# Six groups of modulation rows move from norm, heads and attention stages into dense stages of a two-block transformer kernel

### What is the reference?

```python
def second_block(x, c, ctx, c_ctx, ada_w, ada_b, ...):
    for l in range(2):
        mod   = silu(c)     @ ada_w[l] + ada_b[l]     # 1024 -> 6144
        mod_c = silu(c_ctx) @ ada_w[l] + ada_b[l]
        sh1, sc1, g1, sh2, sc2, g2 = split(mod, 6)
        h = rmsnorm(x, norm_mix_g[l]) * (1 + sc1) + sh1
        x = x + g1 * mixer(h)
        h2 = rmsnorm(x, norm_ffn_g[l]) * (1 + sc2) + sh2
        x = x + g2 * moe(h2)
        ...                                            # ctx likewise, with mod_c
```

### What was edited?

The six groups get other hosts, all of them dense stages: (0,0) in `l1` (56 pieces), (0,1) in `l3` (16 pieces), (0,2) in `l5` (16), (1,0) in `lg` (20), (1,1) in `le` (24, six token tiles), (1,2) in `lf` (16, six token tiles). Loads and stores of a group are issued by Pool instead of SyncE, the matmuls stand ahead of eight chosen pieces, the rows without a scale are still copied by ScalarE, and those with one are made on VectorE in one instruction from PSUM. A dense stage with a guest has seven accumulator banks in place of eight.

```diff
-def norm_phase(..., columns=None, side=None):
+def norm_phase(..., columns=None):
...
-def linear_phase(nc, name, parts, loads=(), RING=6, RAW=6, ahead=None, clear=None):
-    BANKS = 8
+def linear_phase(nc, name, parts, loads=(), RING=6, RAW=6, ahead=None, clear=None, host=None):
+    BANKS = 7 if host else 8
...
+        extra = host(s) if host else None
+        steps = [3 + m * (min(len(pieces) - 3, 38) - 3) // (KD - 1) for m in range(KD)]
+        rows_at = steps[-1] + 1 + RING
         block = s.block()
+        if extra:
+            @block.gpsimd
+            def _(pool):
+                extra.begin(pool)
+                extra.sync(pool)
...
         def _(pe):
             for n, (g, c, k) in enumerate(pieces):
+                if extra and n in steps:
+                    extra.tensor(pe, steps.index(n), KD)
                 pe.wait_ge(lo_done, n + 1)
...
         def _(act):
+            if extra:
+                extra.prepare(act)
             for n in range(len(pieces) + LAG):
+                if extra and n == rows_at:
+                    extra.scalar(act)
...
         def _(v):
+                if extra and n == rows_at:
+                    extra.vector(v)
...
 class ModulationSide:
     def scalar(self, act):
         for i in range(len(self.groups)):
             act.wait_ge(self.mm_done, KD * (i + 1))
             for q in range(4):
+                if q in self.scaled[i]:
+                    continue
                 act.activation(self.row[...], self.ps[...], ACT.Copy).then_inc(self.row_done, 1)
-    def pool(self, pool):
...
-                pool.wait_ge(self.row_done, 4 * i + q + 1)
-                pool.tensor_scalar(row, row, 1.0, None, ALU.add).then_inc(self.one_done, 1)
-                pool.wait_ge(self.one_done, done)
-                pool.tensor_tensor(row, row, self.gain[i][...], ALU.mult).then_inc(self.gain_done, 1)
+    def vector(self, v):
...
+                v.wait_ge(self.mm_done, KD * (i + 1))
+                v.scalar_tensor_tensor(out=self.row[...], in0=self.ps[...], scalar=1.0,
+                                       in1=self.gain[i][...], op0=ALU.add, op1=ALU.mult).then_inc(self.gain_done, 1)
```

More of the change, by code:

```diff
@@ L197, in bc_row, with norm_phase @@
     return ap.rearrange("(a n) -> a n", a=1).to_broadcast([P, n])
-def norm_phase(nc, name, xs, tab, gain, hT=None, htok=None, mods=None, ahead=None, columns=None, side=None):
+def norm_phase(nc, name, xs, tab, gain, hT=None, htok=None, mods=None, ahead=None, columns=None):
     n = len(xs)
@@ L222, in norm_phase @@
         evacs = [sum(per[:t]) for t in range(n + 1)]
-        extra = side(s) if side else None
         def turned(d, t, half):
@@ L253, in _ @@
                 ahead(sp)
-            if extra:
-                extra.begin(sp)
-                extra.sync(sp)
         @block.scalar
@@ L280, in _ @@
                 turn(n - 1)
[L281 to L287, removed]
         @block.vector
@@ L335, in _ @@
                             mm.then_inc(t_done, 1)
-                    if extra and t < n - 1:
-                        extra.tensor(pe, t, n - 1)
 class Ahead:
@@ L507, in _, with heads_phase @@
                 split_lo(v, lo, bank, hi).then_inc(lo_done, 1)
-def heads_phase(nc, name, tab, items, T, side=None, pool=None):
+def heads_phase(nc, name, tab, items, T, pool=None):
     with Scope(nc, name) as s:
@@ L623, in _ @@
         def _(act):
-            if extra:
-                extra.prepare(act)
             for j, (i, t) in enumerate(jobs):
@@ L637, in _ @@
                 act.activation(dst[0] if pair else dst, turned(j), ACT.Copy).then_inc(evac, 1)
[L638 to L644, removed]
         @block.tensor
@@ L650, in _ @@
                     mix.tensor(pe, j)
-                if extra:
-                    extra.tensor(pe, j, len(jobs))
                 pe.wait_ge(y_done, j + 1)
@@ L660, in _, with difference_phase @@
                 mm.then_inc(t_done, 1)
-def difference_phase(nc, name, tab, qT, kT, value, nlam, o, side=None):
+def difference_phase(nc, name, tab, qT, kT, value, nlam, o):
     jobs = [(h, t) for h in range(4) for t in range(NT)]
@@ L685, in both @@
             return psS[j % 2][:, :].rearrange("p (c n) -> p c n", c=2)[:, :, lo:hi]
[L687 to L695, removed]
         @block.tensor
@@ L734, in _ @@
                     turn(j - 2)
-                if extra and j < nj:
-                    extra.tensor(pe, j, nj)
         @block.scalar
         def _(act):
-            if extra:
-                extra.prepare(act)
             for j in range(nj + 3):
@@ L763, in _ @@
                                        bias=nm[:, j, c:c + 1], accum_out=sm[:, j, c:c + 1]).then_inc(exp_done, 1)
-            if extra:
-                extra.scalar(act)
         @block.vector
@@ L2483, in store @@
             l, g = self.groups[i]
-            sp.wait_ge(self.row_done, 4 * i + 4)
             ready = sum(len(x) for x in self.scaled[:i + 1])
+            sp.wait_ge(self.row_done, 4 * (i + 1) - ready)
             if ready:
@@ L2511, in scalar @@
             for q in range(4):
+                if q in self.scaled[i]:
+                    continue
                 act.activation(self.row[32 * q:32 * q + 2, i, :], self.ps[i % 2][32 * q:32 * q + 2, :], ACT.Copy
                                ).then_inc(self.row_done, 1)
-    def pool(self, pool):
-        done = 0
+    def vector(self, v):
         for i in range(len(self.groups)):
             for q in self.scaled[i]:
-                done += 1
-                row = self.row[32 * q:32 * q + 2, i, :]
-                pool.wait_ge(self.row_done, 4 * i + q + 1)
-                pool.tensor_scalar(row, row, 1.0, None, ALU.add).then_inc(self.one_done, 1)
-                pool.wait_ge(self.one_done, done)
-                pool.tensor_tensor(row, row, self.gain[i][32 * q:32 * q + 2, :], ALU.mult).then_inc(self.gain_done, 1)
+                v.wait_ge(self.mm_done, KD * (i + 1))
+                v.scalar_tensor_tensor(out=self.row[32 * q:32 * q + 2, i, :], in0=self.ps[i % 2][32 * q:32 * q + 2, :], scalar=1.0,
+                                       in1=self.gain[i][32 * q:32 * q + 2, :], op0=ALU.add, op1=ALU.mult).then_inc(self.gain_done, 1)
     def tensor(self, pe, step, steps):
@@ L2534, in tensor @@
             ps = self.ps[i % 2]
-            if k == 0 and i >= 2:
-                pe.wait_ge(self.row_done, 4 * (i - 1))
             pe.wait_ge(self.w_in[n % self.ring], 16 * (n // self.ring + 1))
@@ L2794, in first_mixer @@
                 linear(lhs, KD, allt, win[:, 1792:3328], 1536, copy_evac(lambda t, c: qkv[:, t, c * 512:(c + 1) * 512])),
-                linear(lhs, KD, allt, win[:, 3328:5376], 2048, gate_evac, on="a")], clear=clear)
+                linear(lhs, KD, allt, win[:, 3328:5376], 2048, gate_evac, on="a")], clear=clear,
+                host=lambda s: modulation.side(s, [(0, 0)], 3, first=True))
             lam_init = 0.8 - 0.6 * math.exp(-0.3 * 0)
@@ L2805, in first_mixer @@
                 dict(src=part(512), heads=8, tiles=range(NT), gain=A["k_norm"], rope=lambda t: t, rope_src=None, axes=1,
[L2806 to L2809, removed]
+                     scale=1.0, dst=turned(kT))], SEQ)
+            difference_phase(nc, "a1", tab, qT, kT, lambda k, h: qkv[:, k, 1024 + h * P:1024 + (h + 1) * P], nlam, o)
             subln_phase(nc, tab, o, A["subln_w"], 1.0 - lam_init)
@@ L2827, in first_mixer @@
             linear_phase(nc, "l3", [linear(operand(o1), 4, allt, A["w_branch_rwkv"], D, mix1),
-                                    linear(operand(o2), 4, allt, A["w_branch_diff"], D, mix2, behind=0)], ahead=ahead)
+                                    linear(operand(o2), 4, allt, A["w_branch_diff"], D, mix2, behind=0)], ahead=ahead,
+                         host=lambda s: modulation.side(s, [(0, 1)], 3))
             ahead = Ahead(q, "l5", A["w_out"], D, 3)
             transpose_phase(nc, "tm", lambda t, k: gates[:, t, k * P:(k + 1) * P], NT, KD, hT, tab, ahead)
-            linear_phase(nc, "l5", [linear(operand(hT), KD, allt, A["w_out"], D, add_evac(xs))], ahead=ahead)
+            linear_phase(nc, "l5", [linear(operand(hT), KD, allt, A["w_out"], D, add_evac(xs))], ahead=ahead,
+                         host=lambda s: modulation.side(s, [(0, 2)], 3))
 def ple(nc, tab, A, xs, modulation):
@@ L2847, in early @@
             ahead.fetch(sp)
-        norm_phase(nc, "np", xs, tab, A["norm_ple"], hT=hT, ahead=early, side=lambda s: modulation.side(s, [(1, 0)], 3))
+        norm_phase(nc, "np", xs, tab, A["norm_ple"], hT=hT, ahead=early)
         transpose_phase(nc, "pq", lambda t, k: pt[:, t, k * P:(k + 1) * P], NT, 2, pT, tab)
@@ L2859, in ple @@
         linear_phase(nc, "lg", [linear(operand(hT), KD, allt, A["w_ple_gate"], D, gate_evac, on="a"),
-                                linear(operand(pT), 2, allt, A["w_ple_proj"], D, add, behind=0)], ahead=ahead)
```

(14 more changed lines are left out.)

### What did one profiled run look like?

How to read it: one execution, slowest core, us unless ns; L and a number is a source line. 1 busy time by engine, 2 the same in 40 slices (tenths; PEclk the granted TensorE clock), 3 DMA queues, 4 the chain that set the end, 5 groups by cost and what they waited for, 6 DMA issues and landing times. The chain is left out here.

```text
span 3720.4 us, 49725 instructions
## 1 busy us (share of the span) xinstructions
PE 3118.3 (84%) x18592; PEld 2535.2 (68%) x18592; DVE 2446.7 (66%) x2650; ACT 1930.0 (52%) x2211; POOL 584.4 (16%) x447
## 2 busy tenths in 40 slices
PE   7786957789999947678859999992998859999993
PEld 5685825668888835456648888871776748888873
DVE  3535246479999943455369999975215559999984
ACT  3312334267777732226247777763215537777762
POOL 0220000012222210000002222212004202222211
PEclk9898978889999978789979999995998979999997
DMA  4006642379999952430159999976111249999992
GB/s 125 1 4 227 208 154 77 132 271 366 376 372 370 364 183 103 176 112 11 57 212 373 373 378 383 374 267 225 58 46 27 60 175 383 368 368 363 365 341 103
DMA packets 226547, 830.58 MB, mean 223 GB/s; under 512 B 69686, under 2 KB 94134, under 8 KB 145756
## 3 DMA queue, kind: packets, MB, share of 16 engines
q1 hardware_dynamic: 194572, 784.09, 57.2%
q0 software_dynamic: 31680, 43.92, 3.4%
q10 hardware_dynamic: 144, 0.52, 0.0%
HBM read 814.46 MB, written 85.43 MB: 242 GB/s over the span
## 5 line engine op out<-in xcount | busy, mean ns | idle before, releaser
L184 DVE TENSOR_TENSOR f3e_w_lo<-f_raw,f3e_w_hi 128x2048 fp32r<-128x2048 f32 x198 | 446.3, 2285 | 6.3 <-ACT f3e_w_hi L179 6.3
L184 DVE TENSOR_TENSOR f1e_w_lo<-f_raw,f1e_w_hi 128x2048 fp32r<-128x2048 f32 x192 | 433.0, 2285 | 5.4 <-ACT f1e_w_hi L179 5.4
L184 DVE TENSOR_TENSOR f2e_w_lo<-f_raw,f2e_w_hi 128x2048 fp32r<-128x2048 f32 x192 | 433.4, 2285 | 4.6 <-ACT f2e_w_hi L179 4.6
L179 ACT ACTIVATE f3e_w_hi<-f_raw 128x2048 fp32r<-128x2048 f32 x198 | 371.0, 1910 | 0.3 <-issue 0.3
L179 ACT ACTIVATE f1e_w_hi<-f_raw 128x2048 fp32r<-128x2048 f32 x192 | 360.0, 1910 | 0.0
L179 ACT ACTIVATE f2e_w_hi<-f_raw 128x2048 fp32r<-128x2048 f32 x192 | 359.8, 1909 | 0.0
L190 PE MATMUL l_psum_acc<-l_w_hi,m_hT_hi 128*128 128x512 f32 x288 | 116.1, 403 | 33.3 <-DVE l_w_lo L184 33.3
L184 DVE TENSOR_TENSOR l_w_lo<-l_raw,l_w_hi 128x512 fp32r<-128x512 f32 x70 | 48.2, 692 | 123.3 <-ACT l_w_hi L179 123.2
L2091 POOL DMA_INDIRECT ybuf<-f1e_y,f_dst x32 | 67.9, 2121 | 339.8 <-DVE f1e_y L2297 339.8
L2091 POOL DMA_INDIRECT ybuf<-f3e_y,f_dst x32 | 67.5, 2109 | 341.9 <-DVE f3e_y L2297 331.4
L2091 POOL DMA_INDIRECT ybuf<-f2e_y,f_dst x32 | 67.8, 2118 | 338.4 <-DVE f2e_y L2297 338.4
(11 more groups left out here) (819 smaller groups left out, 8836.4 us busy)
## 6 DMA issues: line engine op xcount, KB each, us to landing
f_raw<-in_moe_w_dram SPq DMA_DIRECT2D x390, 1024.0 KB, 7.5
f_raw<-in_w_gate_dram SPq DMA_DIRECT2D x64, 1024.0 KB, 7.9
f_raw<-in_w_up_dram SPq DMA_DIRECT2D x64, 1024.0 KB, 7.3
f_raw<-in_w_down_dram SPq DMA_DIRECT2D x64, 1024.0 KB, 6.6
ybuf<-m_zeros SPq DMA_DIRECT2D x11, 2048.0 KB, 13.7
l_raw<-in_w_in_dram SPq DMA_DIRECT2D x56, 256.0 KB, 9.2
h_adaw<-in_ada_w_dram SPq DMA_DIRECT2D x8, 1024.0 KB, 6.6
a_adaw<-in_ada_w_dram SPq DMA_DIRECT2D x8, 1024.0 KB, 5.0
```

The lines of the kernel that those rows point to most:

```text
L179: return act.activation(dst, src, ACT.Copy)
L184: return v.tensor_tensor(dst, src, hi.bitcast(F32), ALU.subtract)
```

### How long did it take before?

| | |
|---|---|
| time, median of three runs | 3726.5 us (3725.76 to 3726.89) |
| the profiled execution's own time | 3722.31 us |
| its span in the profile | 3720.4 us |
| TensorE busy | 3118.3 us (84%) |
| VectorE busy | 2446.7 us (66%) |
| ScalarE busy | 1930.0 us (52%) |
| Pool busy | 584.4 us (16%) |
| mean DMA rate | 223 GB/s |
| mean granted TensorE clock | 0.911 |

### What happened to the run time?

New time over old: 0.9964, so close to no change.

The change takes 3714.59 us (median of six runs, 3713.48 to 3718.49) against 3726.97 us for six runs of the kernel before: a ratio of 0.9964, 95% interval 0.9952 to 0.9977. That is 12 us less; 3712 us was predicted.

The account below looks back on a forecast made before the run. Dense stages were taken as bound by TensorE, the old hosts by waiting for their guest; 87 us given back less 73 us paid nets 14 us, so 3712 us, range 3690 to 3733.

Parts of the forecast that it names:

- 87 us given back: Norm, heads and attention stages losing their guest: 31 us in np, 12 ne, 13 no, 11 h1, 13 a1, 7 he.
- 73 us paid: Dense stages taking in guests: 52 us of bursts, 14 us of late first weights, 7 us of stores and shared bandwidth.
- What the old hosts give back: In np, ne, no, h1, a1, he: waits for the guest's loads, rows, Pool's scaling and stores vanish, about 87 us.
- What a burst costs: On TensorE's path in dense stages: eight matmul instructions take 0.97 us; nine bursts a group, six groups, 52 us.
- The first burst's late weights: Ahead of piece 3 in each dense stage: Pool's six or eight small loads delay weights, 2 to 3 us, 14 in all.
- the forecast's strongest rival: Pool's queue delivers 1 MB loads too slowly; TensorE waits half a microsecond at most of 48 bursts: 24 us more, 3736 us.
- The other costs, late stores in `l3` and `l5` and shared bandwidth in `l1`: Stores may end after the last evacuation in l3, l5; l1's loads share bandwidth with clearing writes: 7 us more.
- The seventh bank costs next to nothing: Dense stages with a guest, seven accumulator banks instead of eight: claimed to cost next to nothing.

### Why was the prediction right, and which of its steps missed?

The forecast was 3712 us as 87 us given back less 73 us paid; measured were 3714.59 us, 12 us less than before. The main cause of the outcome: two large sums that nearly cancel. The stages that lost their guest give back 85.2 us, and the dense stages, in whose inside TensorE is full before and after (31.00 us busy of 31.00 in a stretch of `l5`), pay 76.3 us. The move by itself is worth nothing that can be measured: with dense hosts and Pool's scaling kept, the kernel took 0.9992 of the time before (0.998 to 1.0003).

That 3712 us lies within 3 us of the result is in part luck. On the paying side the bursts cost 10 us more than forecast and the late weights 14 us less, 7 of the 76.3 us are placed nowhere below, and the net of the stages, 8.9 us, is itself 3.5 us off the difference of the medians.

- **What the old hosts give back: right.** The norm `np` was put at 31 us from a norm of the same shape without a guest (11.5 us from first transposes to end, against 42.7): measured 30.9. `ne` 12 against 13.3, `no` 13 against 14.1, `h1` 11 against 10.7, `he` 7 against 8.6. Only the attention `a1` was too high, 13 against 7.6. There TensorE had waited 2.3 us for one load of the guest, against 14.1 us in `np`; that the other bursts had stood in gaps of its loop was not tested.
- **What a burst costs: mis-sized.** It was priced at 0.97 us from start to start, 52 us in all. In the dense stages each costs 1.17 us, with the steps in and out of it, 10.3 us a group and 62 us in all. With the product matmuls of all 48 bursts issued twice the kernel took 40 us more, which shows that dense stages pay TensorE's time one for one; the second bursts, without those steps, start 0.86 us behind the first, and 48 of them make 41 us.
- **The first burst's late weights, 2 to 3 us a stage, 14 in all: wrong.** None of 48 bursts waited for a load, which answers the forecast's strongest rival too, half a microsecond of waiting at most of them. Pool issues its small loads in about 3 us and each 1 MB load in 0.53 us, and the dense stage takes longer than was assumed to reach piece 3: in `lg` the first 1 MB load is issued at 1417.3 us and the first burst stands at 1426.2.
- **The other costs, late stores in `l3` and `l5` and shared bandwidth in `l1`, put at 7 us: 7.3 found, in part elsewhere.** ScalarE waits ahead of `l1` for the condition vector before it splits its first piece; the timeline after has:

```profile
322.62 0.22 ACT L2477 ACTIVATE g_silu_c<-l_adac 128x16 f32<-128x16 f32 x1 [4.44 <-DMA l_adac<-in_c_ctx_dram]
322.74 0.61 ACT L179 ACTIVATE l_w_hi<-l_raw 128x512 fp32r<-128x512 f32 x1
```

The first split stood at 319.3 us before, so this is some 3 us. Inside `l1` TensorE waits twice, 3.9 us:

```profile
354.24 0.50 PE L190 MATMUL l_psum_acc<-l_w_hi,m_hT_hi 128*128 128x512 f32 x1 [1.07 <-DVE m_qkv L2712]
...
378.22 1.96 ACT L179 ACTIVATE l_w_hi<-l_raw 128x512 fp32r<-128x512 f32 x3 [8.56 <-DMA l_raw<-in_w_in_dram]
...
380.90 0.50 PE L190 MATMUL l_psum_acc<-l_w_hi,m_hT_hi 128*128 128x512 f32 x1 [2.84 <-DVE m_qkv L2712]
```

- **"The seventh bank costs next to nothing": wrong in `l1`.** Both waits are for an evacuation, and before the change TensorE had none in `l1`. By the code, with seven banks the fourth tile of a chunk takes the bank of the first tile of the chunk before; VectorE empties it only behind a split five pieces ahead, and that split waits 8.56 us for its load. The load's delay belongs to it, and that fits the forecast of shared bandwidth: inside `l1` ScalarE waited 24.7 us for weight pieces before and 62.7 us after. In the kernel with doubled bursts, whose TensorE is slower, one such wait of 0.6 us is left. How much of the 3.9 us is the bank's and how much the late load's was not tried, as the guest needs a bank.
- **The clock, left out of the sum.** It differs between profiles of one kernel. In six microseconds from `l3`'s first matmul on, the granted clock was 0.72 before and 0.50 after, with 19 matmuls in one case and 14 in the other:

```profile
613.10:619.10 6.00, 6.00 (x19) 4.79 (x20) 2.80 (x5) 2.45 (x5) 0.00 (x0) 0.72 0.81 260
```

```profile
612.50:618.50 6.00, 6.00 (x14) 4.80 (x15) 3.18 (x5) 2.56 (x5) 2.55 (x5) 0.50 0.89 296
```

The first is 1.2 GHz, then 2.4 GHz; the second is 1.2 GHz throughout. A second profile of the change has 0.76 in the same stretch:

```profile
612.10:618.10 6.00, 6.00 (x20) 4.87 (x21) 3.21 (x5) 2.77 (x5) 2.58 (x6) 0.76 0.84 273
```

There `l3` took 61.0 us where the first had 62.4. So the colder start is not fixed by the change; about 1.4 of the 11.8 us that `l3` seems to pay go with it.
- **What the prediction did not see: which half of the change pays.** It counted Pool's scaling as part of what leaves with the guest. Put on VectorE with every group left in its old host, it gives 18 us by itself (0.995 of before, 0.9934 to 0.9967), at least as much as the change. And the six moves are not alike. Moving (1,0) alone out of `np`, where TensorE waited 14.1 us for loads, with its rows on VectorE, gives 18 us too (0.9951). With rows on VectorE and that one move, the kernel takes 0.9907 of the time before, 26 us less than the change on the same chip: the other five moves together cost what they cost TensorE and give back less.

By stage, with the rows on VectorE in both, a move gives back 4.2 us in `h1`, 7.9 in `a1`, 24.6 in `np`, 10.9 in `ne`, 8.4 in `he` and 8.7 in `no`, and costs 9.4 to 18.7 us in the dense stage. Only `np` clears its price by far. The largest loss is the move from `h1` to `l1`. In the profiles of the two kernels on the same chip, five moves undone and the change, it gives back 4.2 us and costs 18.9, which is 14.7 of the 21 us that the five moves lose by stage; the other four give back 8.5, 8.6, 7.5 and 11.4 us for 10.4, 11.4, 9.9 and 10.5, so each of them is near even.

Two things stay open. The rows are worth 3.4 us in `l5` once the groups are moved, where the ratios to the kernel before, not measured on one chip, differ by 9 to 10 us; the expert stages, which no kernel touches, differ by up to 7 us between profiles. And the spans of the two single profiles differ by 7.9 us where the medians differ by 12.4: the profiled execution of the kernel before took 3722.31 us, 4.7 under its median, and in which stage it gained them is not known.

The trace has 1.49 and 1.26 us a row on Pool and 0.71 us (1.42 for two) for VectorE's one instruction that does both, a ratio of 3.9. The Trainium skill, "GPSIMD Engine Reference", section 3.1, advises VectorE for elementwise work and gives 1.96 for a `tensor_tensor` of 2048 elements. Step for step the trace agrees, 1.26 against 0.71 us is 1.8; the rest of the 3.9 is that one instruction does the work of two.

### What carries over to other kernels?

Work put under a stage is only free where the engine it needs has idle time: a dense stage that is full on TensorE pays for every guest matmul, and for the step in and out of each burst. Price a move per host, what the old one stops waiting for against what the new one pays, and make only the moves that clear it; here one of six did clearly, and one lost 15 us. And look first at the guest's own serial tail (copy, scale, store), since shortening it in place gave at least as much as moving everything.

### What did the runs show of the hardware?

- A burst of eight 128x2 by 128x512 fp32 matmuls in four column groups costs 1.17 us between full-width matmuls and 0.86 us behind another such burst, at the 2.4 GHz level; 0.31 us goes into the change from one kind to the other and back and into the last burst's end.
- Row operations of 2x512 cost 1.49 us (one operand) and 1.26 us (two operands) on Pool, against 0.71 us for VectorE's fused one, read straight from PSUM.
- 1 MB loads issued by Pool landed in 5.5 to 8.0 us (medians by tile) beside dense stages, those issued by SyncE in 4.9 to 9.0 us beside the old hosts. The stages differ, so this does not compare the two queues by themselves.
